# Who rounds and who subtracts: x and the second weight tile at the start of a fused decoder step, and the order of the first weight tile

## The chip, the cores and the metric

One core of a Trainium2 chip runs the kernel. The metric is the device time of one execution in microseconds (us); lower is better. Times before are the median of three timed runs; one further execution was profiled, and its trace is what the rows below come from.

## What is computed

One decoder layer is run for a prompt of 512 tokens and a sample group of 8 x 4 tokens, model width 1024. All work is in float32. The part that matters here is the first product of the layer, the input projection of all 544 tokens:

```python
h = jnp.einsum('bld,de->ble', x, w_in)          # x: (.., 1024), w_in: (1024, 5632)
rq, rk, rv, rg, mq, mk, mv, ga, gb = jnp.split(h, cuts, axis=-1)
# retention over rq, rk, rv, rg; MoBA attention over mq, mk, mv; gates ga, gb
y = merged @ w_out
x = layer_norm(ALPHA * x + y, ln1_g, ln1_b)
x = layer_norm(ALPHA * x + hier_moe(x, ...), ln2_g, ln2_b)
```

Retention, attention, the gated merge and the mixture of experts follow; none of their code is changed.

## The kernel before

The kernel writes out the instruction stream of each engine by hand (TensorE, VectorE, ScalarE, GpSimd, and SyncE, which issues most DMAs); they meet only at semaphores, with waits like `pe.wait_ge(s_xs, q + 1)`. An engine takes its own stream in order, so a wait holds up all that stands behind it on that engine.

A float32 product is made of three products of parts. A value is rounded to the type `fp32r` (the high part), and the difference is kept as the low part, also `fp32r`. `split_products` (L742) adds high weight x high x, high weight x low x and low weight x high x into the same accumulator. So every operand must be split before TensorE can use it: one rounding copy, then one subtraction.

x stands transposed in `xT`, 8 blocks of 128 model columns by 544 tokens. ScalarE loads it in XQ = 4 pieces of two blocks each (L1222, semaphores `s_xT`), then issues small loads: the identity, the page table, `bm`, and the parameters `gng`, `wr` and `br` (L1224 to L1229). SyncE loads the first four weight tiles of 128 x 1024 into `w_ring` (L548 to L551); tile 1 waits until x piece 2 has landed, and tiles 2 and 3 and the constants `cst` follow it. Later tiles refill the ring as VectorE has split the ones before (L554).

VectorE (from L1579) splits weight tile 0 into `w_hi[0]`, `w_lo[0]` (`split_weights`, L1572: L1575 rounds, L1577 subtracts), then for each piece of x rounds it into `xa_hi` (L1583) and subtracts into `xa_lo` (L1584, semaphore `s_xs`), then splits weight tile 1. After that it splits tile n + 2 once TensorE is through tile n (semaphore `s_proj`), and copies transposed results.

TensorE runs `group(i, True)` for i = 0, 1 in a hardware loop (L830): eight weight tiles, for each 2 halves of 272 tokens x 8 blocks x 3 products = 48 products into two accumulator banks, half 0 to the end and then half 1 (`project_split`, L749). In the first tile half 0 waits for each piece of x (L752). ScalarE copies each finished tile to `stage` (L1240, in a loop), GpSimd copies it on, and TensorE transposes it one tile later (`turn`, L778). GpSimd first copies the 32 sample columns of x (L1459, semaphore `s_xsr`). "Token-major" groups behind that (`row_group`) use x as the stationary operand.

Of the kernel before, what the change touches and what calls it, by code (L numbers as in the profile page):

```python
# [26 lines left out]
F32 = mybir.dt.float32  # L27
# [3 lines left out]
ALU = mybir.AluOpType  # L31
ACT = mybir.ActivationFunctionType
AX = mybir.AxisListType.X

P = 128
D = 1024
KD = D // P
NP, NS = 512, 32
T = NP + NS
HALF = T // 2  # L40
# [109 lines left out]
def hybrid_step(nc, xT_d, x_d, w_tiles, w_out_d, w_router, b_router, b_merge, gn_g, ln1_g, ln1_b, ln2_g, ln2_b,  # L150
# [3 lines left out]
    with ExitStack() as ctx:  # L154
# [3 lines left out]
        def sem(name):  # L158
            return ctx.enter_context(nc.semaphore(name))
# [30 lines left out]
        xT = tile3(XT, KD, T)  # L190
# [12 lines left out]
        xa_hi, xa_lo = under(0, [("xa_hi", [P, KD, T]), ("xa_lo", [P, KD, T])])  # L203
# [112 lines left out]
        s_trd = sem("token_major_written")  # L316
        s_row_w = sem("token_major_rows_written")
        s_rows = sem("token_major_rows_projected")
        s_xsr = sem("sample_x_copied")
        s_fmc = sem("feature_major_copied")  # L320
        s_kst = sem("k_stored")
        s_out = sem("outputs_stored")
        s_hi = sem("weights_high_parts")
        s_xs = sem("x_piece_split")
        s_sp = sem("weights_split")
        s_kdec = sem("retention_keys_scaled")
        s_qs = sem("sample_queries_spread")
# [197 lines left out]
        def _(sp):  # L525
# [21 lines left out]

            for j in range(4):  # L548
                if j == 1:
                    sp.wait_ge(s_xT[XQ - 2], 16)  # L550
                sp.dma_start(w_ring[:, j, :], w_tile(j)).then_inc(s_w[j], 16)  # L551
            sp.dma_start(cst[:, P:NCONST], const_d[:, P:NCONST]).then_inc(s_cst, 16)

# [6 lines left out]
                refill(i)  # L560
            sp.wait_ge(s_id, 32)
            sp.wait_ge(s_xs, XQ)
            sp.wait_ge(s_xsr, 1)
            key_pages(0)
            for i in range(3, 7):
                for j in range(4):
# [169 lines left out]
        def _(pe):  # L736
# [9 lines left out]
                mm(out, w_hi[b][:, w], x_lo[:, k_x, cols], start=False, stop=False)  # L746
                return mm(out, w_lo[b][:, w], x_hi[:, k_x, cols], start=False, stop=stop)  # L747

            def project_split(b, bank, half, x_hi, x_lo, first=False):  # L749
                for k in range(KD):  # L750
                    if first and k % (KD // XQ) == 0:
                        pe.wait_ge(s_xs, k // (KD // XQ) + 1)  # L752
                    m = split_products(ps[:, bank, 0:HALF], b, k, x_hi, x_lo, k,
                                       slice(half * HALF, (half + 1) * HALF), k == 0, k == KD - 1)
                return m
# [2 lines left out]
            pe.sem_inc(s_tr, 2)  # L758
            pe.sem_inc(s_gu, 1)

            def group(i, token_major):
                for j in range(4):
                    n = 4 * i + j
                    pe.wait_ge(s_sp, n + 1)
                    if token_major:
                        pe.wait_ge(s_pev, n + 1)
                    else:
                        pe.wait_ge(s_pev, n - 11)
                        pe.wait_ge(s_row_w, rows_written(RG, 4) if j % 2 == 0 else rows_written(MV, 1))
                    project_split(j % 2, 2 * (j % 2), 0, xa_hi, xa_lo, first=j == 0 and token_major)  # L770
                    project_split(j % 2, 2 * (j % 2) + 1, 1, xa_hi, xa_lo).then_inc(s_proj, 1)
                    if token_major:
                        if j > 0:
                            turn(n - 1, j - 1)
                if token_major:
                    turn(4 * i + 3, 3)
# [10 lines left out]
            def row_group(g):  # L787
                banks = ROW_BANKS[g]
                for j in range(4):
                    n = 4 * g + j  # L790
                    pe.wait_ge(s_sp, n + 1)
                    w = (w_hi[j % 2][:].rearrange("p (k n) -> p k n", k=2), w_lo[j % 2][:].rearrange("p (k n) -> p k n", k=2))
                    for t in range(4):
                        if j == 0:
                            if g == RV and t < 2:
                                pe.wait_ge(s_pev, 2 + 7)
                            elif g == RV and t == 2:
                                pe.wait_ge(s_pev, 2 + 8)
                            elif g == RG and t < 3:
                                pe.wait_ge(s_trd, 2 + (7, 8, 8)[t])  # L800
                            elif g == RG and t == 3:
                                pe.wait_ge(s_row_w, rows_written(RV, 0))
                            elif g == MV:
                                pe.wait_ge(s_row_w, (rows_written(RV, 2), rows_written(RV, 3), rows_written(RV, 4),
                                                     rows_written(RG, 0))[t])
                        out = ps[:, banks[t], :]
                        for u in range(2):
                            k = 2 * j + u
                            hi, lo = xa_hi[:, k, t * P:(t + 1) * P], xa_lo[:, k, t * P:(t + 1) * P]
                            mm(out, hi, w[0][:, u, :], start=k == 0, stop=False)  # L810
                            mm(out, hi, w[1][:, u, :], start=False, stop=False)  # L811
                            m = mm(out, lo, w[0][:, u, :], start=False, stop=k == KD - 1)  # L812
                        if j == 3:
                            m.then_inc(s_rows, 1)
                    if j == 1:
                        if g == RV:
                            pe.wait_ge(s_xsr, 1)
                        if g == RV:
                            pe.wait_ge(s_trd, 2 + 7)
                        else:  # L820
                            pe.wait_ge(s_row_w, rows_written(RV, 1) if g == RG else rows_written(RG, 1))
                    if j % 2 == 1:
                        for u in range(4):
                            k = 2 * (j - 1) + u
                            m = mm(ps[u * NS:(u + 1) * NS, banks[4], :], x_s[:, k, :],
                                   w_ring[:, j - 1 + u // 2, u % 2 * 512:(u % 2 + 1) * 512],
                                   start=j == 1, stop=j == 3, skip_group_check=True)
                    m.then_inc(s_proj, 1)

            with pe.Fori(0, 2) as i:  # L830
                group(i, True)
            for g in ROW_GROUPS:
                row_group(g)
            with pe.Fori(5, 7) as i:
# [384 lines left out]
        def _(act):  # L1219
# [4 lines left out]
            act.dma_start(ident, const_d[:, 0:P]).then_inc(s_id, 16)  # L1224
            act.dma_start(pt_i[:], page_table).then_inc(s_id, 16)
            act.dma_start(bm[:], b_merge).then_inc(s_par, 16)
            act.dma_start(gng, gn_g.partition_broadcast(P)).then_inc(s_par, 16)
            act.dma_start(wr[:], w_router).then_inc(s_par, 16)
            act.dma_start(br[:], b_router.partition_broadcast(P)).then_inc(s_par, 16)  # L1229
# [220 lines left out]
        def _(pool):  # L1450
# [3 lines left out]
            pool.sem_inc(s_idle, 1)  # L1454
            pool.sem_inc(s_ovd, 1)

            for q in range(XQ):
                pool.wait_ge(s_xT[q], 16)
            pv.tensor_copy(x_s, xT[:, :, NP:T]).then_inc(s_xsr, 1)  # L1459

            with pool.Fori(0, 2) as i:
                for j in range(4):
# [100 lines left out]
        def _(dve):  # L1563
# [15 lines left out]
            split_weights(0, 0, 16, 0, s_sp)  # L1579
            for q in range(XQ):  # L1580
                k = slice(q * KD // XQ, (q + 1) * KD // XQ)
                dve.wait_ge(s_xT[q], 16)
                ch.link(v.tensor_copy(xa_hi[:, k, :], xT[:, k, :]))  # L1583
                v.tensor_tensor(xa_lo[:, k, :], xT[:, k, :], xa_hi[:, k, :].bitcast(F32), ALU.subtract  # L1584
                                ).then_inc(s_xs, 1)
            split_weights(1, 1, 16, 1, s_sp)
            with dve.Fori(0, 2) as i:
                for j in range(4):
                    n = 4 * i + j
# [562 lines left out]
```

## Time and profile before

| what | us |
|---|---|
| timed runs, median of 3 (lowest, highest) | 650.89 (650.85, 651.5) |
| profiled execution, its own time | 648.7 |
| span of its trace, first to last instruction | 646.8 |
| TensorE busy in the span | 603.8 |
| VectorE, ScalarE, GpSimd busy | 304.4, 146.5, 71.0 |

In the rows, PE is TensorE's products, PEld its weight loads, DVE VectorE, ACT ScalarE, POOL GpSimd, SP SyncE; a q behind the name is the engine's DMA queue. L745 is line 745 of the kernel. "out<-in" names the tensors; the brackets at the end of a line tell how long the engine had been idle and what released it. Ends of products are modelled, so the distance of two starts tells the pace and the printed duration does not.

### The profile page before, as it was taken

What the parts mean: (1) busy time and instruction counts of PE and PEld (TensorE: products, weight loads), DVE (VectorE), ACT (ScalarE), POOL (GpSimd) and SP (SyncE); (2) the same over time, 40 slices, a digit from 0 to 9 for tenths busy, and PEclk for the clock granted to TensorE, in tenths of its full rate; (3) what the DMA queues carried; (4) which work ended last, traced back from release to release, by engine and by line L of the source; (5) the groups of instructions that cost most, each with busy time, mean ns of one, the idle gap of its engine ahead of it and who ended that gap; (6) DMA issues with size and microseconds to landing.
All of it is one profiled execution on the core that took longest, in us unless ns stands there. A gap on an engine that the chain in (4) does not pass through costs nothing.

```text
span 646.8 us, 10452 instructions
## 1 busy us (share of the span) xinstructions
PE 603.8 (93%) x4204; PEld 483.6 (75%) x4204; DVE 304.4 (47%) x596; ACT 146.5 (23%) x301; POOL 71.0 (11%) x75
## 2 busy tenths in 40 slices
PE   3999999999998999899999999999987799999984
PEld 2999777789985665699999999988876455555431
DVE  6343443455327678534344555465468122222237
ACT  0010010310036445710002121222020222323222
POOL 0010500300023000000000000000001233222115
PEclk9999999999999999999999999999979899999998
DMA  8624131135606618222334320199276899999865
GB/s 311 254 66 145 56 126 65 66 140 195 206 1 184 183 57 243 70 71 93 131 111 151 131 66 21 78 377 416 92 295 250 312 401 419 417 415 414 329 238 222
DMA packets 46382, 126.37 MB, mean 195 GB/s; under 512 B 6305, under 2 KB 19745, under 8 KB 42114
## 3 DMA queue, kind: packets, MB, share of 16 engines
q1 hardware_dynamic: 40288, 114.10, 48.2%
q0 software_dynamic: 4752, 8.93, 3.8%
q10 hardware_dynamic: 1298, 2.73, 1.1%
q8 instruction: 31, 0.51, 0.3%
q14 instruction: 13, 0.11, 0.1%
HBM read 116.49 MB, written 17.43 MB: 207 GB/s over the span
## 4 chain that ended last, share of the span: by engine, by line
PE 83%; DVE 9%; ACT 3%; DMA 3%; issue 2%; SPq 0%; POOLq 0%; DVEq 0%; ACTq 0%
PE ps L747 10%; PE ps L745 10%; PE ps L746 9%; PE ps L1143 9%; PE ps L740 6%; PE ps L1158 5%; PE ps L810 4%; PE ps L812 3%; PE ps L811 3%; PE ps L1018 2%; PE ps L1019 2%; PE ps L1017 2%; PE ps L1083 2%; PE ps L1085 2%; PE ps L1084 2%
## 5 line engine op out<-in xcount | busy, mean ns | idle before, releaser
L745 PE MATMUL ps<-xa_hi,w_hi 128*128 128x272 f32 x512 | 149.1, 291 | 12.1 <-DVE xa_lo L1584 11.2
L747 PE MATMUL ps<-xa_hi,w_lo 128*128 128x272 f32 x512 | 148.5, 290 | 0.0
L746 PE MATMUL ps<-xa_lo,w_hi 128*128 128x272 f32 x512 | 147.8, 289 | 0.0
L745 PEld LDWEIGHTS ps<-xa_hi,w_hi 128*128 128x128 f32 x512 | 96.9, 189 | 14.2 <-issue 11.7
L1575 DVE CAST w_hi<-w_ring 128x1024 fp32r<-128x1024 f32 x50 | 35.9, 717 | 139.7 <-PE ps L747 68.8
L746 PEld LDWEIGHTS ps<-xa_lo,w_hi 128*128 128x128 f32 x512 | 97.0, 189 | 0.0
L747 PEld LDWEIGHTS ps<-xa_hi,w_lo 128*128 128x128 f32 x512 | 96.8, 189 | 0.0
L1577 DVE TENSOR_TENSOR w_lo<-w_ring,w_hi 128x1024 fp32r<-128x1024 f32 x50 | 62.9, 1258 | 1.7
L1143 PE MATMUL ps<-arena,work 128*64 128x256 f32 x416 | 53.1, 392 | 2.2 <-ACT work L1411 2.2
L1516 POOL DMA_INDIRECT work<-x_rows,idx_i x13 | 13.3, 1026 | 323.8 <-DVE idx_i L1989 295.5
L1143 PEld LDWEIGHTS ps<-arena,work 128*64 128x64 f32 x416 | 31.5, 141 | 17.0 <-ACT work L1411 2.7
L810 PE MATMUL ps<-w_hi,xa_hi 128*128 128x512 f32 x96 | 38.4, 400 | 0.0
L812 PE MATMUL ps<-w_hi,xa_lo 128*128 128x512 f32 x96 | 37.9, 395 | 0.0
L811 PE MATMUL ps<-w_lo,xa_hi 128*128 128x512 f32 x96 | 37.7, 393 | 0.0
L2029 DVE COPY work<-ps 128x512 f32<-128x512 f32 x31 | 20.0, 686 | 36.5 <-PE ps L1158 36.5
L1019 PE MATMUL ps<-o_parts,w_lo 128*128 128x272 f32 x128 | 36.9, 288 | 0.0
L1018 PE MATMUL ps<-o_parts,w_hi 128*128 128x272 f32 x128 | 36.9, 288 | 0.0
L1017 PE MATMUL ps<-o_parts,w_hi 128*128 128x272 f32 x128 | 36.9, 288 | 0.0
L1352 ACT ACTIVATE scratch<-ps,bm 128x544 f32<-128x544 f32 x16 | 11.5, 716 | 110.4 <-PE ps L747 110.4
L2023 DVE TENSOR_TENSOR work<-work,ps 128x128 f32<-128x128 f32 x16 | 4.6, 288 | 52.6 <-ACT work L1416 52.6
L740 PEld LDWEIGHTS ps<-cst,work 128*128 128x128 f32 x120 | 13.3, 140 | 20.0 <-issue 20.0
L1158 PE MATMUL ps<-arena,work 128*64 128x512 f32 x104 | 27.1, 605 | 0.4 <-ACT work L1420 0.4
(303 smaller groups left out, 963.3 us busy)
## 6 DMA issues: line engine op xcount, KB each, us to landing
w_ring<-w_tiles SPq DMA_DIRECT2D x52, 512.0 KB, 3.6
arena<-experts SPq DMA_DIRECT2D x26, 1024.0 KB, 14.5
arena<-experts SPq DMA_DIRECT2D x26, 512.0 KB, 17.3
arena<-kT_pool SPq DMA_DIRECT2D x16, 256.0 KB, 3.1
out<-arena SPq DMA_DIRECT2D x4, 1024.0 KB, 6.1
arena<-v_pool SPq DMA_DIRECT2D x16, 256.0 KB, 3.0
arena<-token_rows SPq DMA_DIRECT2D x8, 512.0 KB, 7.0
arena<-w_out SPq DMA_DIRECT2D x5, 512.0 KB, 4.4
```

Of the source, the lines that this page charges most:

```text
L740: return nc.tensor.transpose(out, in_, ident[0:rows, 0:rows])
L745: mm(out, w_hi[b][:, w], x_hi[:, k_x, cols], start=start, stop=False)
L746: mm(out, w_hi[b][:, w], x_lo[:, k_x, cols], start=False, stop=False)
L747: return mm(out, w_lo[b][:, w], x_hi[:, k_x, cols], start=False, stop=stop)
L810: mm(out, hi, w[0][:, u, :], start=k == 0, stop=False)
L811: mm(out, hi, w[1][:, u, :], start=False, stop=False)
L812: m = mm(out, lo, w[0][:, u, :], start=False, stop=k == KD - 1)
L1017: mm(out, w_hi[w_buf(m)][:, w], o_r[:, hi + k, cols], start=k == 0, stop=False)
L1018: mm(out, w_hi[w_buf(m)][:, w], o_r[:, lo + k, cols], start=False, stop=False)
L1143: m = mm(ps[s * CAP:(s + 1) * CAP, 2 + u, 0:2 * P], xgT[:, u, k, s * CAP:(s + 1) * CAP], wgu(slots[s], k), start=k == 0, stop=k == KD - 1)
L1158: m = mm(ps[s * CAP:(s + 1) * CAP, 4 + 2 * u + half, :], hidT[:, u, s * CAP:(s + 1) * CAP], wd(slots[s], half), start=True, stop=True)
L1577: v.tensor_tensor(w_lo[b][:], w_ring[:, j, :], w_hi[b][:].bitcast(F32), ALU.subtract).then_inc(done, 1)
```

## The change

ScalarE gets the rounding of the four pieces of x and of weight tile 1; VectorE keeps the subtractions and the whole of tile 0. For its first weight tile TensorE takes each piece of x for both halves at once, into two banks in turn: four products of the high parts, four with the low weights, four with the low x, each kind behind its own semaphore. SyncE issues weight tile 1 after x piece 1 rather than piece 2. ScalarE issues the loads of `gng`, `wr` and `br` behind its roundings. GpSimd copies the sample columns after the four pieces are split rather than when they have landed, and counts on `s_xs`. The two groups of TensorE are written out instead of looped. The token-major groups stay as they are but for the name of a semaphore.

```diff
@@ SyncE
             for j in range(4):
                 if j == 1:
-                    sp.wait_ge(s_xT[XQ - 2], 16)
+                    sp.wait_ge(s_xT[1], 16)
                 sp.dma_start(w_ring[:, j, :], w_tile(j)).then_inc(s_w[j], 16)
...
             sp.wait_ge(s_xs, XQ)
-            sp.wait_ge(s_xsr, 1)
+            sp.wait_ge(s_xs, XQ + 1)
@@ TensorE
-            def project_split(b, bank, half, x_hi, x_lo, first=False):
+            def project_split(b, bank, half, x_hi, x_lo):
                 for k in range(KD):
-                    if first and k % (KD // XQ) == 0:
-                        pe.wait_ge(s_xs, k // (KD // XQ) + 1)
...
+            def first_tile():
+
+                def part(x_, w_, q, start, stop):
+                    for k in range(q * KD // XQ, (q + 1) * KD // XQ):
+                        for half in range(2):
+                            m = mm(ps[:, half, 0:HALF], w_[0][:, k * P:(k + 1) * P],
+                                   x_[:, k, half * HALF:(half + 1) * HALF], start=start and k == 0, stop=stop and k == KD - 1)
+                    return m
+
+                pe.wait_ge(s_hi, 1)
+                for q in range(XQ):
+                    pe.wait_ge(s_xr, q + 1)
+                    part(xa_hi, w_hi, q, True, False)
+                    pe.wait_ge(s_sp, 1)
+                    part(xa_hi, w_lo, q, False, False)
+                    pe.wait_ge(s_xs, q + 1)
+                    m = part(xa_lo, w_hi, q, False, True)
+                m.then_inc(s_proj, 1)
+
             def group(i, token_major):
                 for j in range(4):
                     n = 4 * i + j
+                    if isinstance(n, int) and n == 0:
+                        first_tile()
+                        continue
...
-            with pe.Fori(0, 2) as i:
-                group(i, True)
+            group(0, True)
+            group(1, True)
@@ ScalarE
             act.dma_start(bm[:], b_merge).then_inc(s_par, 16)
+            for q in range(XQ):
+                k = slice(q * KD // XQ, (q + 1) * KD // XQ)
+                act.wait_ge(s_xT[q], 16)
+                A(xa_hi[:, k, :], xT[:, k, :], ACT.Identity).then_inc(s_xr, 1)
+            act.wait_ge(s_w[1], 16)
+            act.wait_ge(s_hi, 1)
+            A(w_hi[1][:], w_ring[:, 1, :], ACT.Identity).then_inc(s_hi, 1)
             act.dma_start(gng, gn_g.partition_broadcast(P)).then_inc(s_par, 16)
@@ GpSimd
-            for q in range(XQ):
-                pool.wait_ge(s_xT[q], 16)
-            pv.tensor_copy(x_s, xT[:, :, NP:T]).then_inc(s_xsr, 1)
+            pool.wait_ge(s_xs, XQ)
+            pv.tensor_copy(x_s, xT[:, :, NP:T]).then_inc(s_xs, 1)
@@ VectorE
             split_weights(0, 0, 16, 0, s_sp)
             for q in range(XQ):
                 k = slice(q * KD // XQ, (q + 1) * KD // XQ)
-                dve.wait_ge(s_xT[q], 16)
-                ch.link(v.tensor_copy(xa_hi[:, k, :], xT[:, k, :]))
+                dve.wait_ge(s_xr, q + 1)
                 v.tensor_tensor(xa_lo[:, k, :], xT[:, k, :], xa_hi[:, k, :].bitcast(F32), ALU.subtract
                                 ).then_inc(s_xs, 1)
-            split_weights(1, 1, 16, 1, s_sp)
+            dve.wait_ge(s_hi, 2)
+            v.tensor_tensor(w_lo[1][:], w_ring[:, 1, :], w_hi[1][:].bitcast(F32), ALU.subtract).then_inc(s_sp, 1)
```

## Rows read from the trace of the kernel before

**Rows 1.** The page, part 1: busy time, share of the span, instructions.

```profile
PE 603.8 (93%) x4204; PEld 483.6 (75%) x4204; DVE 304.4 (47%) x596; ACT 146.5 (23%) x301; POOL 71.0 (11%) x75
```

**Rows 2.** TensorE's waits, 0 to 60 us: waited for, us in total, times, longest.

```profile
PE ps L745 <- DVE xa_lo L1584: 11.2, 4, 9.7
```

**Rows 3.** VectorE in order of time: start us, us, line, operation [idle before].

```profile
5.67 0.69 DVE L1575 CAST w_hi<-w_ring 128x1024 fp32r<-128x1024 f32 x1 [5.67 <-DMA w_ring<-w_tiles]
6.39 1.23 DVE L1577 TENSOR_TENSOR w_lo<-w_ring,w_hi 128x1024 fp32r<-128x1024 f32 x1
...
8.29 1.29 DVE L1584 TENSOR_TENSOR xa_lo<-arena,xa_hi 128x1088 fp32r<-128x1088 f32 x1
...
14.30 1.29 DVE L1584 TENSOR_TENSOR xa_lo<-arena,xa_hi 128x1088 fp32r<-128x1088 f32 x1
...
16.23 1.23 DVE L1577 TENSOR_TENSOR w_lo<-w_ring,w_hi 128x1024 fp32r<-128x1024 f32 x1
```

**Rows 4.** TensorE in order of time, first tile and start of the second.

```profile
9.73 0.56 PE L745 MATMUL ps<-xa_hi,w_hi 128*128 128x272 f32 x1 [9.73 <-DVE xa_lo L1584]
10.09 0.43 PE L746 MATMUL ps<-xa_lo,w_hi 128*128 128x272 f32 x1
...
11.00 0.43 PE L747 MATMUL ps<-xa_hi,w_lo 128*128 128x272 f32 x1
...
13.68 0.39 PE L745 MATMUL ps<-xa_hi,w_hi 128*128 128x272 f32 x1 [0.24 <-DVE xa_lo L1584]
...
16.37 0.29 PE L747 MATMUL ps<-xa_hi,w_lo 128*128 128x272 f32 x1
16.50 0.29 PE L745 MATMUL ps<-xa_hi,w_hi 128*128 128x272 f32 x1
...
19.50 0.29 PE L745 MATMUL ps<-xa_hi,w_hi 128*128 128x272 f32 x1
```

**Rows 5.** ScalarE and its DMA queue (ACTq) in order of time, to 20 us.

```profile
3.90 0.36 ACTq L1226 DMA_DIRECT2D bm<-b_merge  x1
...
6.13 1.28 ACT L1240 ACT_TABLE_LOAD   x1 [6.13 <-issue]
19.70 0.62 ACT L1240 ACTIVATE scratch<-ps 128x544 f32<-128x544 f32 x1 [12.29 <-PE ps L747]
```

**Rows 6.** The four loads of x: issue ns and starts, us to landing.

```profile
L1222 ACTq DMA_DIRECT2D arena<-xT x4: 412/455/657, 0.7 to 2.1; - x4
...
DMA to landing us min/median/max: 5.1/6.4/7.8
```

**Rows 7.** SyncE's queue, 7 to 8.5 us: issue of the second weight tile.

```profile
8.50 0.33 SPq L551 DMA_DIRECT2D w_ring<-w_tiles  x1
```

**Rows 8.** ScalarE in order of time, 253 us: a rounding of one weight tile.

```profile
253.71 1.06 ACT L1303 ACTIVATE w_hi<-w_ring 128x1024 fp32r<-128x1024 f32 x1 [1.02 <-PE ps L926]
```

**Rows 9.** DMA issues, 8 to 8.5 us: KB each, us to landing.

```profile
w_ring<-w_tiles SPq DMA_DIRECT2D x1, 512.0 KB, 6.0
```

**Rows 10.** Busy by window: PE, PEld, DVE, ACT, POOL, PEclk, DMA share, GB/s.

```profile
11.00:11.50 0.50, 0.43 (x2) 0.10 (x1) 0.50 (x1) 0.00 (x0) 0.00 (x0) 1.00 0.04 8
```

**Rows 11.** The page, part 6: weight tiles, KB each, median us to landing.

```profile
w_ring<-w_tiles SPq DMA_DIRECT2D x52, 512.0 KB, 3.6
```

**Rows 12.** GpSimd in order of time, 10 us: the sample columns of x.

```profile
10.12 0.39 POOL L1459 COPY arena<-arena 128x256 f32<-128x256 f32 x1 [9.70 <-DMA arena<-xT]
```

**Rows 13.** Busy by window, columns as in rows 10: two later stretches.

```profile
480.00:484.00 4.00, 4.00 (x30) 3.92 (x29) 2.58 (x13) 1.56 (x3) 0.00 (x0) 0.50 1.01 422
...
504.00:508.00 4.00, 3.09 (x16) 1.77 (x18) 0.00 (x0) 2.14 (x3) 0.99 (x1) 0.61 0.95 355
```

**Rows 14.** VectorE's waits, 0 to 60 us, columns as in rows 2.

```profile
DVE w_hi L1575 <- DMA w_ring<-w_tiles: 5.7, 1, 5.7
```

**Rows 15.** VectorE in order of time, 33 us: the fifth weight tile's rounding.

```profile
33.75 0.67 DVE L1575 CAST w_hi<-w_ring 128x1024 fp32r<-128x1024 f32 x1
```

**Rows 16.** DMA issues, 10.7 to 11.2 us: weight tile 4, us to landing.

```profile
w_ring<-w_tiles SPq DMA_DIRECT2D x1, 512.0 KB, 12.7
```

More of the change, by code:

```diff
@@ L318, in hybrid_step @@
         s_rows = sem("token_major_rows_projected")
-        s_xsr = sem("sample_x_copied")
         s_fmc = sem("feature_major_copied")
@@ L323, in hybrid_step @@
         s_hi = sem("weights_high_parts")
-        s_xs = sem("x_piece_split")
+        s_xr = sem("x_piece_rounded")
+        s_xs = sem("x_pieces_split_and_sample_x_copied")
         s_sp = sem("weights_split")
@@ L769, in group @@
                         pe.wait_ge(s_row_w, rows_written(RG, 4) if j % 2 == 0 else rows_written(MV, 1))
-                    project_split(j % 2, 2 * (j % 2), 0, xa_hi, xa_lo, first=j == 0 and token_major)
+                    project_split(j % 2, 2 * (j % 2), 0, xa_hi, xa_lo)
                     project_split(j % 2, 2 * (j % 2) + 1, 1, xa_hi, xa_lo).then_inc(s_proj, 1)
@@ L816, in row_group @@
                         if g == RV:
-                            pe.wait_ge(s_xsr, 1)
+                            pe.wait_ge(s_xs, XQ + 1)
                         if g == RV:
```

## The prediction

> **What bounds the kernel now.** The page's totals come first: TensorE is busy 603.8 us of a 646.8 us span [rows 1], so an edit to the other engines counts only where TensorE stands still for them. The next view is TensorE's waits in the first 60 us: one entry carries nearly all of it, 11.2 us in 4 waits for the low part of x [rows 2]. The third is the order of time from 5 to 20 us. There VectorE works without a break: it rounds and subtracts the first weight tile (from 5.67 us), then rounds and subtracts each of the four pieces of x, ending at 14.30 + 1.29 = 15.59 us, and only then the second weight tile, done at 16.23 + 1.23 = 17.46 us [rows 3]. TensorE takes its first product at 9.73 us, 0.15 us after the first low piece (8.29 + 1.29 = 9.58), and has to stop for each later piece. The last six products of half 0 end the stretch (the sixth starts at 16.37), all 24 of half 1 follow from 16.50, and the second tile starts at 19.50 [rows 4]. That is the place: TensorE is fed by one engine that does two jobs, and half 1 is done only after half 0 has waited for all four pieces. Meanwhile ScalarE has issued its DMAs, loaded its table at 6.13 us and sits idle 12.29 us until 19.70 [rows 5].
>
> **The change part by part.**
>
> *Rounding x on ScalarE.* The first x load is issued at 0.7 us, the last at 2.1, and they land 5.1, 6.4 (median) and 7.8 us later [rows 6], so the pieces land at about 5.8, 7.2, 8.5 and 9.9 us; the third agrees with SyncE, which waits for it and goes on at 8.50 [rows 7]. ScalarE is free of its first seven DMA issues at 3.90 + 0.36 = 4.26 us. The table load stands at 6.13, 13 us ahead of the activation it belongs to, so it doesn't sit behind that activation's wait; 0.34 us after the last issue, as before, gives 4.60 + 1.28 = 5.88 us [rows 5]. One rounding on ScalarE of 128x1024 takes 1.06 us [rows 8], so a piece of 1088 columns takes about 1.13. The pieces are rounded at 7.0, 8.3, 9.6 and 11.0 us (each from the later of its landing and the end of the one before).
>
> The Trainium skill, ScalarE: Activation LUTs, section Rules for kernel authors, speaks against this: plain arithmetic belongs on VectorE. The trace agrees on the price of one tile, 1.06 us on ScalarE against 0.69 on VectorE [rows 3, 8]; by the rule the five moved roundings would lose 5 x 0.37 = 1.9 us, and by the rows they lose nothing, since ScalarE's time here is idle.
>
> *VectorE only subtracts.* It is done with the first weight tile at 7.62 us as now. Four subtractions of 1.29 us follow [rows 3]: 8.9, 10.2, 11.5, 12.8 us; each high piece is there in time (7.0, 8.3, 9.6, 11.0), so this line ends 2.8 us earlier than 15.59.
>
> *The second weight tile.* SyncE now issues it after piece 1, at about 7.2 us, not at 8.50 [rows 7]. From issue to landing it took 6.0 us here [rows 9], and in the middle of that, 11.0 to 11.5 us, the DMA engines were used at 0.04 [rows 10], after the many small packets of the three parameter loads that ScalarE had queued. Those are now issued behind the roundings. Median over the kernel is 3.6 us [rows 11]. So it lands between 10.8 and 13.2 us; the nearer row is 3.6 plus some sharing with the last x piece, about 11.5. Then ScalarE rounds it (to 12.6, or 14.3 at the late end) and VectorE subtracts in 1.23 us: ready at 14.0, or 15.5 at the late end. GpSimd's copy of the sample columns moves from 10.12 us to behind the last piece, beside this subtraction; it takes 0.39 us [rows 12], so if the two exclude each other the ready time is at most 15.9. An earlier second tile could also hold up the last piece of x: 512 KB ahead of it are worth some 1.3 us at the pace at which the x pieces land (544 KB every 1.35 us), which moves the last low piece from 12.8 to at most 14.1 us.
>
> *The new order of the first tile.* 48 products as now, no loads added, but both halves take each piece, high part first. The first can start when x piece 0 is rounded: 7.0 + 0.15 = 7.15 us, against 9.73. What then counts is the pace. In the first stretch one product follows another every 0.2275 us ((11.00 - 10.09) / 4, the first step 0.36), later every 0.125 ((19.50 - 16.50) / 24) [rows 4]: TensorE's lower clock level (1.2 GHz) and its higher (2.4 GHz), although the profile's clock column reads 1.00 there too [rows 10]. The faster pace is first seen at 13.68, 3.95 us after the first product. Two other slow stretches tell how long it may last: 480 to 484 us, fully busy and granted 0.50 all through, and 504 to 508, mean 0.61, which is 3.1 us at 0.50 [rows 13]. I take 4.4 us: a little above 3.95, because one row shows more than 4.0. In 4.4 us go 1 + (4.4 - 0.36) / 0.2275 = 18.8 products, and the other 29.2 take 3.65 us: 8.05 us in all, and the first tile ends at 15.2 us. By 3.1 us it ends at 14.6, by 6.0 at 15.9. No product waits for data at this pace: piece 0's low part is wanted at 9.2 (there 8.9), the last low part at about 14.7 (there by 12.8 to 14.1), and the second tile at 15.2 (there 14.0, late end 15.9).
>
> *The rest.* The first two groups are written out for TensorE rather than looped. No row of before prices that apart; the nearest is the first pass of the loop, where every instruction is new to TensorE as well and the step is 0.125 us [rows 4], so I cost it at nothing. ScalarE's copy of tile 0 comes after its three parameter issues (about 1.1 us at the 0.36 us of the issue shown) and perhaps one more table load (1.28 us) [rows 5], so at some 15 to 17 us; its reader on TensorE comes only after tile 1, at about 21 us, and that slack covers it. Without the cover TensorE would wait the difference.
>
> *Sum.* The second tile starts at 15.2 in place of 19.50: 4.3 us, between 3.6 and 4.9 for the pace alone. What follows is released by semaphores relative to TensorE and shifts with it. Against the profiled execution's own 648.7 us (span 646.8) that is 644.4; that execution lies 2.2 us under the median of the timed runs, 650.89, so the prediction is 650.89 - 4.3 = 646.6 us.
>
> **The rivals.**
>
> *The second tile comes late.* If the idle stretch of the DMA engines was not the parameter loads' doing, the tile lands as now at 8.50 + 6.0 = 14.5 us [rows 7, 9]; rounding and subtracting end at 16.8, with GpSimd's copy 17.2. Gain 2.3, time 648.6. For it: tiles 1 to 3 and the constants all stood issued and nothing moved. Against: the small packets end just before.
>
> *TensorE stays slow for the whole first tile.* 7.15 + 0.36 + 47 x 0.2275 = 18.2 us, gain 1.3, time 649.6. The kernel's rows show no slow stretch that long under full load, but the new order changes bank with every product, which no stretch shown here does. The Trainium skill, TensorE: Matmul & The Clock Gate, section "A second HAM failure mode: psum-queue depth-cycling", describes a kernel that cycles through banks and falls back to the slow clock; by that rule this rival's 649.6 is the time, and no row here bears it out.
>
> *ScalarE starts late.* If the new table load stands behind the wait for piece 0, the first rounding ends at 5.8 + 1.28 + 1.13 = 8.2, TensorE starts at 8.35 and the change does less than it says: gain 3.1, time 647.8.
>
> *The gain is used up later.* In the first 60 us VectorE waits for a weight transfer only once, for the first [rows 14]. The next tile with a transfer that hardly moves is number 4: issued at about 10.8 it lands 12.7 us later, 23.5 [rows 16], and is split at 33.75 [rows 15], after the change 29.5. Six microseconds would have to go before it costs anything; then the time is 650.9.
>
> *Slower.* Products to alternating banks could each show what is now hidden behind the next one: 0.29 us long but 0.125 apart [rows 4]. At 0.165 us for 47 changes that is 7.8 us, an end at 23.0, 3.5 later than now: 654.4. It turns the gain into a loss from 4.3 / 47 = 0.09 us a change on. Against it: from 16.37 to 16.50 half 0 gives way to half 1, another bank, at the usual step of 0.13.
>
> **How the numbers follow.** Forecast 0.60 (646.6, its own range 645.9 to 647.4), late second tile 0.14, slow throughout 0.08, late ScalarE 0.07, used up 0.07, slower 0.04. A difference of 0.2%, 1.3 us, is about what a measurement of this kernel can tell from none. Faster by more: 0.60 + 0.14 + 0.07 + half of the slow case = 0.85; within: the other half and the used-up case, 0.11; slower 0.04. The range reaches from 645.4, half a microsecond under the forecast's own lower end, to 649.6; left out are the last two cases, half of the slow one and a little of the forecast's own tails.
>
> **What would show it.** Five roundings of 1.05 to 1.13 us on ScalarE, the first at about 5.9; four subtractions on VectorE without a break from 7.62 to 12.8; TensorE's first product at 7.2 and its 49th at 15.2 with no wait for low parts in between; the second tile's load landing before 13.2; every later stage shifted by the same amount. Wrong, if TensorE waits ahead of tile 1, if products in the first tile stand further apart than 0.125 us once the fast pace is reached, or if the shift shrinks between 20 and 60 us.

## The result and the profile after

The changed kernel took 644.75 us (median of 5, 644.24 to 645.41) against 650.89 us (median of 5, 648.82 to 651.54) of the kernel before: a ratio of 0.9908, 95% interval 0.9889 to 0.9927, so 4.8 to 7.2 us less, 6.1 by the medians. The prediction, 646.6 us with a range from 645.4, had the sign and the place, but the time lies 0.65 us below its range. The profiled execution tells another size: its own time is 645.41 us and its span 643.6, 3.2 under the 646.8 of before. Why these two differ is what most of the experiments are about.

The first tile after, in order of time (start us, us, engine, line, operation, count, idle time before it and what ended it); the rows answer to [rows 3 to 5, 8, 12]:

```profile
5.72 0.69 DVE L1601 CAST w_hi<-w_ring 128x1024 fp32r<-128x1024 f32 x1 [5.72 <-DMA w_ring<-w_tiles]
5.90 1.11 ACT L1250 ACTIVATE xa_hi<-arena 128x1088 fp32r<-128x1088 f32 x1
...
7.16 1.25 PE L764 MATMUL ps<-xa_hi,w_hi 128*128 128x272 f32 x4 [7.16 <-ACT xa_hi L1250]
7.25 1.11 ACT L1250 ACTIVATE xa_hi<-arena 128x1088 fp32r<-128x1088 f32 x1 [0.24 <-DMA arena<-xT]
7.60 4.89 DVE L1609 TENSOR_TENSOR xa_lo<-arena,xa_hi 128x1088 fp32r<-128x1088 f32 x4
...
10.00 1.11 ACT L1250 ACTIVATE xa_hi<-arena 128x1088 fp32r<-128x1088 f32 x1 [0.29 <-DMA arena<-xT]
10.02 1.11 PE L764 MATMUL ps<-xa_hi,w_hi 128*128 128x272 f32 x4
...
11.53 1.06 ACT L1253 ACTIVATE w_hi<-w_ring 128x1024 fp32r<-128x1024 f32 x1 [0.42 <-DMA w_ring<-w_tiles]
...
12.55 0.39 POOL L1485 COPY arena<-arena 128x256 f32<-128x256 f32 x1 [12.12 <-DVE xa_lo L1609]
12.62 1.40 DVE L1612 TENSOR_TENSOR w_lo<-w_ring,w_hi 128x1024 fp32r<-128x1024 f32 x1
12.73 0.86 PE L764 MATMUL ps<-xa_hi,w_hi 128*128 128x272 f32 x4
13.43 0.66 PE L764 MATMUL ps<-xa_hi,w_lo 128*128 128x272 f32 x4
...
15.43 0.66 PE L764 MATMUL ps<-xa_lo,w_hi 128*128 128x272 f32 x4
15.93 0.29 PE L745 MATMUL ps<-xa_hi,w_hi 128*128 128x272 f32 x1
16.13 0.63 ACT L1267 ACTIVATE scratch<-ps 128x544 f32<-128x544 f32 x1 [3.54 <-PE ps L764]
```

Three engines now share the work: ScalarE rounds from 5.90, VectorE subtracts from 7.60 to 12.49 without a break, and TensorE has no bracket of idle time after its first product at 7.16. Groups of four products start 0.9 us apart at first and 0.5 us later; the change of pace lies in the group at 12.73. The second tile starts at 15.93 us, before at 19.50 [rows 4]. TensorE's waits in the first 60 us (waited for, us in total, times, longest) say the same; the 11.2 us in four waits [rows 2] have become one, for the first piece:

```profile
PE ps L764 <- ACT xa_hi L1250: 7.2, 1, 7.2
PE ps L740 <- ACT scratch L1267: 0.2, 1, 0.2
```

On the page TensorE is as busy as before and VectorE and ScalarE have swapped 3.4 against 4.4 us [rows 1]:

```profile
PE 604.2 (94%) x4204; PEld 484.7 (75%) x4204; DVE 301.0 (47%) x591; ACT 150.9 (23%) x305; POOL 71.0 (11%) x75
```

So the first tile ran in the order worked out and ended 3.57 us earlier in this trace, where 4.3 had been forecast, yet the timed gain is larger.

### The profile page after: what moved, and what is told of

Its sections match the earlier page's. It is cut to its first block, busy times and chain, and to the rows that moved or that the text cites. A ratio compares the mean times of both kernels' runs of the same rounds, so it can differ in the third digit from the quotient of the medians.

```text
span 643.6 us, 10433 instructions
## 1 busy us (share of the span) xinstructions
PE 604.2 (94%) x4204; PEld 484.7 (75%) x4204; DVE 301.0 (47%) x591; ACT 150.9 (23%) x305; POOL 71.0 (11%) x75
## 4 chain that ended last, share of the span: by engine, by line
PE 83%; DVE 7%; DMA 4%; ACT 3%; issue 2%; SPq 0%; POOLq 0%; DVEq 0%; ACTq 0%
PE ps L747 9%; PE ps L745 9%; PE ps L746 9%; PE ps L1163 9%; PE ps L740 6%; PE ps L1178 4%; PE ps L830 4%; PE ps L832 3%; PE ps L831 3%; PE ps L1038 3%; PE ps L1039 3%; PE ps L1037 2%; PE ps L1103 2%; PE ps L1104 2%; PE ps L1105 2%
## 5 line engine op out<-in xcount | busy, mean ns | idle before, releaser
L745 PE MATMUL ps<-xa_hi,w_hi 128*128 128x272 f32 x496 | 143.4, 289 | 0.9 <-DVE o_parts L1791 0.9
L747 PE MATMUL ps<-xa_hi,w_lo 128*128 128x272 f32 x496 | 143.3, 289 | 0.0
L746 PE MATMUL ps<-xa_lo,w_hi 128*128 128x272 f32 x496 | 142.7, 288 | 0.0
L745 PEld LDWEIGHTS ps<-xa_hi,w_hi 128*128 128x128 f32 x496 | 93.4, 188 | 2.1 <-issue 2.0
L746 PEld LDWEIGHTS ps<-xa_lo,w_hi 128*128 128x128 f32 x496 | 93.4, 188 | 0.0
L747 PEld LDWEIGHTS ps<-xa_hi,w_lo 128*128 128x128 f32 x496 | 93.2, 188 | 0.0
L1379 ACT ACTIVATE scratch<-ps,bm 128x544 f32<-128x544 f32 x16 | 11.5, 716 | 110.4 <-PE ps L747 110.4
```

Source lines behind the costliest of these rows:

```text
L745: mm(out, w_hi[b][:, w], x_hi[:, k_x, cols], start=start, stop=False)
```

## Experiments

The milestone that most of them use is the start of ScalarE's copy of tile 0, which TensorE's last product of that tile releases (19.70 in [rows 5], 16.13 after), some 0.2 us after the second tile's first product. Every time is compared with that of the kernel before on the same chip; on the three chips of the experiments its medians are 648.98, 650.7 and 649.34 us.

### More executions of the kernel before

Three runs are the kernel before without any edit, one has TensorE's first two groups written out:

```diff
-            with pe.Fori(0, 2) as i:
-                group(i, True)
+            group(0, True)
+            group(1, True)
```

The first unchanged one:

> The kernel before, unchanged, to see more of its executions. Theory (slow start): in most executions TensorE stays at its lower clock level well past 13.68 us, because the first tile feeds it with pauses; the profiled execution of before was one of the luckier ones. Then the executions fall into two groups, near 648.8 and near 651 us, and a profile of the longer kind has its second weight tile start 1.5 to 2.5 us later than 19.50 us, with product steps near 0.23 us past 16.5 us. Rival (later stages): the 2.2 us between the groups arise after the first tile; then the second tile starts at 19.5 us within 0.2 in either kind.

Measured: 648.41 to 652.09 us over 12 executions, median 650.06, beside 35 more from 647.94 to 651.94 (median 648.98). The executions scatter over some 4 us. Its trace, by TensorE's product rows of the first tile and ScalarE's copy:

```profile
15.80 0.60 PE L745 MATMUL ps<-xa_hi,w_hi 128*128 128x272 f32 x1 [0.24 <-DVE xa_lo L1584]
16.20 0.43 PE L746 MATMUL ps<-xa_lo,w_hi 128*128 128x272 f32 x1
...
17.33 0.43 PE L745 MATMUL ps<-xa_hi,w_hi 128*128 128x272 f32 x1
18.01 0.34 PE L745 MATMUL ps<-xa_hi,w_hi 128*128 128x272 f32 x1
18.44 0.28 PE L745 MATMUL ps<-xa_hi,w_hi 128*128 128x272 f32 x1
...
20.88 0.63 ACT L1240 ACTIVATE scratch<-ps 128x544 f32<-128x544 f32 x1 [13.32 <-PE ps L747]
```

L745 comes every third product: 0.68 us apart (17.33 to 18.01) is the slow pace, 0.37 the fast. The fast pace comes at about 18.1 us here, at 13.68 in the trace that the prediction rests on [rows 4], and tile 0 ends 1.2 us later. Yet this execution is as short as the predicted-from one (648.66 us, span 646.8): it is still 1.1 us behind at 224 us and no longer at 613, so a later stage gave back what the start lost, and the start alone doesn't explain the scatter.

> The kernel before, with TensorE's first two groups written out instead of looped, nothing else. Slow start and my prediction (written out costs nothing): 650.9 us within 0.5. Rival (the extra gain over the prediction comes from the loop that is gone): 648.8 us or less, and the second to eighth tiles start earlier by that much in the profile.

Measured: 649.36 us, ratio to before 1.0009 (0.9994 to 1.0024): no difference that these runs can tell (0.4 us less to 1.6 more), so the written-out groups are not where the gain comes from. Its first tile is that of before and gives one more sample of the start:

```profile
20.95 0.63 ACT L1240 ACTIVATE scratch<-ps 128x544 f32<-128x544 f32 x1 [13.43 <-PE ps L747]
```

> The kernel before, for one more look at its first tile. So far its second tile started at 19.50 in one trace and at 20.7 in another, by how long the slow pace lasted. Theory (base): the later start is the usual one: 20.2 us or more here. Rival: 19.5 within 0.2, and the extra gain over the prediction is not in the first tile.

> The same as the run before it: theory 20.2 us or more, rival 19.5 within 0.2.

Measured: one execution each, 651.74 and 651.34 us. The copy of tile 0 in the first and, below it, in the second of them:

```profile
21.59 0.62 ACT L1240 ACTIVATE scratch<-ps 128x544 f32<-128x544 f32 x1 [14.02 <-PE ps L747]
```

```profile
19.23 0.43 PE L745 MATMUL ps<-xa_hi,w_hi 128*128 128x272 f32 x1
19.83 0.29 PE L745 MATMUL ps<-xa_hi,w_hi 128*128 128x272 f32 x1
20.20 0.29 PE L745 MATMUL ps<-xa_hi,w_hi 128*128 128x272 f32 x1
...
21.52 0.63 ACT L1240 ACTIVATE scratch<-ps 128x544 f32<-128x544 f32 x1 [13.99 <-PE ps L747]
```

Both have the slow pace up to about 19.7 us, about ten microseconds after their first product. In five traces of this first tile the second tile starts at 19.50, 20.68, 20.75, 21.39 and 21.32 us, mean 20.73. The one with which I worked is the earliest.

It is the odd one in another row too. There the DMA engines were used at 0.04 from 11.0 to 11.5 us [rows 10], which I put down to the three parameter loads. In the four other traces these loads stand in the same place, and from 11 to 12 us the DMA engines were used at 0.83 to 1.06; weight tile 1 landed at 12.8 to 13.4 us there, not at 14.5.

### The changed kernel again

> The changed kernel, unchanged, against more executions of the kernel before. Theory (base): my working was right in its size, 4.3 us, and the base was wrong: 650.89 is a high median of three executions that scatter from 648 to 652. Then before has a median near 649.0 and this one 644.7, a difference of 4.0 to 5.0 us; the second weight tile starts at 14.8 to 16.3 us. Rival (the change gives more than its first tile): the difference stays at 5.7 us or more.

Measured: 645.1 us (643.23 to 645.98, six executions) against 650.7 (648.55 to 653.67, 23), ratio 0.9914 (0.9889 to 0.994). The difference of medians, 5.6 us, is just under the rival's 5.7 and over the theory's 5.0; the interval, 3.9 to 7.2 us, holds both, and before had a median of 650.7 on this chip, not 649.0, so this half of the theory isn't borne out here (on the other two chips it was 648.98 and 649.34). The first tile:

```profile
11.90 0.77 PE L764 MATMUL ps<-xa_lo,w_hi 128*128 128x272 f32 x4
12.50 0.67 PE L764 MATMUL ps<-xa_hi,w_hi 128*128 128x272 f32 x4
...
15.50 0.29 PE L745 MATMUL ps<-xa_hi,w_hi 128*128 128x272 f32 x1
15.70 0.63 ACT L1267 ACTIVATE scratch<-ps 128x544 f32<-128x544 f32 x1 [3.03 <-PE ps L764]
```

The fast pace comes at about 12.2 us, 5.0 after the first product; in the first trace at about 13.1, 5.9 after it. Second tile at 15.50 and 15.93, mean 15.7: 5.0 us before the mean of the kernel before. What follows is not shorter: from the copy of tile 0 to the end of the span the five traces with the old first tile take 627.1, 625.9, 627.5, 628.2 and 627.9 us, the two of the changed kernel 627.5 and 628.4. Both of these are the longest execution of their run, though (645.41 and 645.98 us), so a shorter remainder in the others isn't excluded.

### Products of a constant tile ahead of x

```diff
+            pv.memset(scratch[:, 2560:2688], 1.0).then_inc(s_kdec, 1)     # GpSimd
...
+            pe.wait_ge(s_kdec, 1)                                          # TensorE, before its first tile
+            for _ in range(48):                                            # 34, 22 with the changed kernel
+                mm(ps[:, 7, 0:P], scratch[:, 2560:2688], scratch[:, 2560:2688], start=True, stop=True)
```

The later waits on `s_kdec` count one more. With the kernel before:

> The kernel before, with 48 products of a constant tile on TensorE while it waits for x. Slow start: the first tile runs at the faster pace in every execution; its end is still set by VectorE's last subtraction (15.6 us) plus 30 products, so the second tile starts at 19.4 us, the median falls to 648.3 to 648.8 us and the spread of the executions to under 1 us. Later stages: the median stays at 650.9 within 0.4, the profile shows the same 19.4 us.

Measured: 650.07 us (646.43 to 651.74), ratio 1.0004 (0.9987 to 1.0022). The trace came out as expected, the times did not: every product of the first tile ran at the fast pace and the second tile started at 19.58 us, 1.2 us before the mean of the five traces, but the time did not fall and the scatter did not shrink.

```profile
19.58 0.29 PE L745 MATMUL ps<-xa_hi,w_hi 128*128 128x272 f32 x1
...
19.78 0.62 ACT L1243 ACTIVATE scratch<-ps 128x544 f32<-128x544 f32 x1 [12.30 <-PE ps L747]
```

The trace shows why one execution may be long all the same. The window from 202 to 206 us (us, busy time of PE, PEld, DVE, ACT, POOL, granted clock, DMA share, GB/s), of this kernel and, below it, of before:

```profile
202.00:206.00 4.00, 3.73 (x18) 3.73 (x19) 2.79 (x7) 0.04 (x1) 0.52 (x1) 0.57 0.83 244
```

```profile
202.00:206.00 4.00, 3.40 (x26) 2.92 (x26) 3.81 (x10) 1.10 (x4) 0.49 (x1) 1.00 0.71 242
```

The granted clock is 0.57 in the first, mostly the lower level, and 1.00 in the second, though TensorE had been busy alike in the 2 us ahead of it (1.37 and 1.34 us), and the next copy in that stage comes 1.7 us later than in before. In the same window the first unedited run and the written-out one read 1.00 too; the two single executions of before, 651.74 and 651.34 us long, read 0.75 and 0.76. So such stretches come and go behind the first tile; what brings them is not shown. My expectation of a narrow scatter was wrong: the first tile is not all that scatters.

With the changed kernel, 34 and then 22 products:

> The changed kernel, with 34 products of a constant tile on TensorE ahead of the first piece of x. Slow start: all 48 products of the first tile run at the faster pace, wait for data, and the second tile starts when its low part is done, at 14.0 us in place of 15.93; median 642.9 us (644.75 less 1.9). Rival (the products of the first tile are held back by data or by the alternation of banks, not by the clock): second tile at 15.5 us or later, median 644.4 or more.

> The changed kernel, with 22 products of a constant tile on TensorE ahead of the first piece of x, so few that they are done by 7.4 us. Slow start: the first tile runs at the faster pace or nearly so, waits for data, and the second tile starts at 14.0 to 14.6 us; the median is 1.3 to 1.9 us under that of the changed kernel. Rival (the time is set elsewhere, by data or later stages): second tile no earlier than 15.5, median within 0.5 of the changed kernel's.

Measured: with 34, 647.63 us, ratio 0.9979 (0.996 to 0.9999); with 22, 644.89 us, ratio 0.9915 (0.9888 to 0.9942). I had taken too little time for one product of the constant tile (0.28 and 0.36 us each, and each stands as two records in the rows): x starts behind the 34 at 10.67 us, behind the 22 at 8.87, and with the 34 the second tile starts at 16.77, later than without them. The rows with the 22 show what the alternation of banks costs:

```profile
1.06 8.05 PE L760 MATMUL ps<-scratch 128*128 128x128 f32 x44 [1.06 <-POOL scratch L1484]
8.87 0.75 PE L767 MATMUL ps<-xa_hi,w_hi 128*128 128x272 f32 x4
9.45 0.67 PE L767 MATMUL ps<-xa_hi,w_lo 128*128 128x272 f32 x4
9.96 0.66 PE L767 MATMUL ps<-xa_lo,w_hi 128*128 128x272 f32 x4
...
14.46 0.66 PE L767 MATMUL ps<-xa_lo,w_hi 128*128 128x272 f32 x4
14.96 0.29 PE L745 MATMUL ps<-xa_hi,w_hi 128*128 128x272 f32 x1
```

The first four take 0.58 us, the 44 behind them 0.125 us each (four in 0.50), with no wait and no fall of the pace: alternating banks don't slow the products. Data didn't hold the first tile of the changed kernel back either, since TensorE waits for none after 7.16 us there; the slow pace of its start did. The second tile starts at 14.96, 0.5 to 1.0 us earlier than without the constant products, but TensorE starts x 1.7 us later, and the time is that of the changed kernel within its interval, not the 1.3 to 1.9 us less that I had expected. It is no better version.

### One part alone

Only the new order, all roundings on VectorE (ScalarE's five are gone, `v.tensor_copy(xa_hi[:, k, :], xT[:, k, :]).then_inc(s_xr, 1)` stands ahead of each subtraction, tile 1 is split as before):

> The changed kernel with every rounding back on VectorE, the new order of the first tile kept. If both parts are needed: VectorE's line ends as before, at 17.46 us with the second tile's low part, and that is when the second tile starts, 17.5 us; median 2.5 to 3.0 under before (2.0 against the profiled start of 19.50, more against slower starts). Rival (the order is the whole of it): second tile at 16.0, median 4.3 under before.

Measured: 646.76 us, ratio 0.9949 (0.9932 to 0.9966). The last products before the second tile, and its start:

```profile
15.84 0.66 PE L764 MATMUL ps<-xa_lo,w_hi 128*128 128x272 f32 x4
16.12 1.30 DVE L1596 TENSOR_TENSOR w_lo<-w_ring,w_hi 128x1024 fp32r<-128x1024 f32 x1
...
17.47 0.39 PE L745 MATMUL ps<-xa_hi,w_hi 128*128 128x272 f32 x1 [0.97 <-DVE w_lo L1596]
```

As worked out: TensorE stops for VectorE's last subtraction, 17.47 us. The order alone brings 3.3 us by the ratio (3.9 by the medians).

Only the roundings, with the old order in tile 0:

```diff
-                    if isinstance(n, int) and n == 0:
-                        first_tile()
-                        continue
...
+                    project_split(j % 2, 2 * (j % 2), 0, xa_hi, xa_lo, first=isinstance(n, int) and n == 0)
```

> The changed kernel with TensorE's old order in the first tile (half 0 to its end, waiting for the low part of each piece, then half 1). If both parts are needed: the first product comes at 9.0 us and then none waits for long; with 5 us at 0.2275 us a product the second tile starts at 17.2 us, 1.3 later than in the changed kernel; median 3.0 us under before. Rival (VectorE's line was the whole of it): the second tile starts at 16.0 or earlier, median 4.3 under before.

Measured: 651.51 us, ratio 1.0013 (0.9994 to 1.0032). Neither expectation: TensorE's first product came at 13.15 us.

```profile
12.54 0.47 ACTq L1255 DMA_DIRECT2D br<-b_router  x1
...
13.15 0.57 PE L745 MATMUL ps<-xa_hi,w_hi 128*128 128x272 f32 x1 [13.15 <-ACTq L1256]
```

It is released by ScalarE's queue, not by data. `act.sem_inc(s_pev, 2)`, by which ScalarE lets TensorE use the accumulators, stands behind the three parameter loads, and these now stand behind the roundings. The changed kernel's own `first_tile` doesn't wait for that signal, and its second tile, which does, comes later than 13 us; so the same move is harmless there and costs four microseconds here. With the signal ahead of the roundings:

> The roundings alone once more, now with ScalarE's signal that the accumulators are free (a plain increment that stands behind the parameter loads in its stream) moved ahead of the roundings. In the first try TensorE's old first tile waited for that signal until 13.1 us. If both parts are needed: the first product comes at 9.0 us, the second tile starts at 16.5 to 17.5 us, some 1 to 1.5 us later than in the changed kernel, and the median lies 3 us under before. Rival (VectorE's line was the whole of it): second tile at 16.0 or earlier.

Measured: 645.66 us against 649.34, ratio 0.9943 (0.9925 to 0.9962). The first product comes at 9.05, and the fast pace at about 13.5:

```profile
9.05 0.57 PE L745 MATMUL ps<-xa_hi,w_hi 128*128 128x272 f32 x1 [9.05 <-DVE xa_lo L1608]
...
17.18 0.29 PE L745 MATMUL ps<-xa_hi,w_hi 128*128 128x272 f32 x1
17.38 0.63 ACT L1266 ACTIVATE scratch<-ps 128x544 f32<-128x544 f32 x1 [4.76 <-PE ps L747]
```

Second tile at 17.18. Each part alone brings it to about 17.3 (one trace each), both together to 15.7: both are needed, and they don't add up, because each removes a part of the same stop.

### The parameter loads back in front

```diff
             act.dma_start(bm[:], b_merge).then_inc(s_par, 16)
+            act.dma_start(gng, gn_g.partition_broadcast(P)).then_inc(s_par, 16)
+            act.dma_start(wr[:], w_router).then_inc(s_par, 16)
+            act.dma_start(br[:], b_router.partition_broadcast(P)).then_inc(s_par, 16)
             for q in range(XQ):
```

> The changed kernel with ScalarE's three parameter loads back ahead of its roundings. Two things are told apart for the second weight tile. If the small packets of these loads hold up what is queued after them: it lands after 14 us, its rounding on ScalarE starts there, and the second tile starts at 16.5 us or later. If the idle stretch of the DMA engines had another reason: the rounding starts at 12.8 us, right behind that of the last piece. In both the first rounding starts at 7.4 us in place of 5.9, TensorE's first product at 8.7, and the second tile at 16.5 to 17.3; median 1 to 1.5 us over the changed kernel.

Measured: 647.03 us, ratio 0.9969 (0.9956 to 0.9982), which leaves 1.2 to 2.9 us of the gain: 1.9 to 2.3 us over the changed kernel's medians on the other chips, where I had expected 1 to 1.5. Lines of the opening:

```profile
7.29 4.14 ACT L1253 ACTIVATE xa_hi<-arena 128x1088 fp32r<-128x1088 f32 x4
...
8.54 1.25 PE L764 MATMUL ps<-xa_hi,w_hi 128*128 128x272 f32 x4 [8.54 <-ACT xa_hi L1253]
...
14.55 1.06 ACT L1256 ACTIVATE w_hi<-w_ring 128x1024 fp32r<-128x1024 f32 x1 [3.13 <-DMA w_ring<-w_tiles]
...
15.65 1.23 DVE L1612 TENSOR_TENSOR w_lo<-w_ring,w_hi 128x1024 fp32r<-128x1024 f32 x1 [2.32 <-ACT w_hi L1256]
...
16.91 0.66 PE L764 MATMUL ps<-xa_lo,w_hi 128*128 128x272 f32 x4
...
17.41 0.29 PE L745 MATMUL ps<-xa_hi,w_hi 128*128 128x272 f32 x1
```

ScalarE is done with x at 11.43 and waits 3.13 us for the second weight tile, which lands at 14.5 us although SyncE issued it at about 7.6. In the changed kernel it was issued at 7.2 and landed at 11.5. The order alone, which also has the loads in front, issued it at 7.2 too, and it landed at 14.5; in the five other runs with the loads behind it landed at 11.6 to 12.4. So, issued at 7.2 to 7.6 us, the large load takes 7.0 to 7.3 us with the three small ones of another queue in front and 4.3 to 5.1 with them behind: they hold it up by some 2 to 3 us. They don't always: in the four further traces of the old first tile, with the small loads in front too, it was issued only at 8.5 to 8.7 us, took 4.3 to 4.7 (6.0 in the first trace) and landed earlier. By what they hold it up isn't shown: here the DMA engines did not stand idle meanwhile, they were used at 0.86 or more in every microsecond from 7 to 15, though from 10 to 11 us they moved 132 GB/s, in the changed kernel 369.

But this is not what delays TensorE. The tile's low part is done at 16.88, and the second tile starts at 17.41 right behind the products of the first, with no wait. It starts late because ScalarE issues the three loads ahead of its table load and first rounding (7.29 in place of 5.90), so TensorE's first product comes at 8.54 in place of 7.16, and because the slow pace lasted about 6.2 us in this execution. Of the 5.0 us at the second tile, 1.7 are lost.

## Why the prediction was right and wrong

*The stage and its prices: right.* The roundings ended at 7.0, 8.4, 9.7 and 11.1 us (worked out 7.0, 8.3, 9.6, 11.0), 1.11 us each; TensorE's first product came at 7.16 (7.15); VectorE's line ended at 12.49 (12.8); the second tile's low part was done at 14.02 (14.0). GpSimd's copy beside it took it from 1.23 to 1.40 us (1.22 in the two runs with constant products, where the copy was over by then), a price between nothing and the 0.39 that I had as a bound. TensorE waited for none of these.

*The pace: right, at the far end.* I took 4.4 us of slow pace and had 3.1 to 6.0 as bounds; it was 5.9 and 5.0, and the second tile started at 15.93 and 15.50, at the upper end of 14.6 to 15.9. The Trainium skill, TensorE: Matmul & The Clock Gate, section What you observe, says that the end of the slow start of back-to-back products varies by half a microsecond either way from run to run. The two traces of the changed kernel agree with it; the five of the old first tile, whose products come with pauses, differ by far more (3.95 to 10 us).

*The base: this is the step that failed.* The sum was "15.2 in place of 19.50", subtracted from the median of the timed runs. 19.50 belongs to an execution in which the fast pace came after 3.95 us. I read that row as the first tile's property and used it only for the length of the slow stretch after the change; the range allowed for no other start before. In four further traces the fast pace came 8.3 to 10 us after the first product, and the second tile started 1.2 to 1.9 us later. Against the mean, 20.73, the change brings 5.0 us and not 4.3: 1.2 more by the start before, 0.5 less by the start after (15.7 for 15.2). That the profiled execution lies 2.2 us under the median was no sign of its early start: the next trace of the same kernel lies as low, with the second tile at 20.68.

What may lie behind the scatter is in the rows too: the kernel before feeds its slow products in bursts of six with pauses between, and the fast pace came after 3.95 us once and after 8.3 to 10 us four times. After the change TensorE is fed without a pause from 7.16 on, and it rose after 5.0 and 5.9 us. In the other four edits that feed it without a pause it rose after about 4.1 (the order alone), 4.5 and 4.9 (the roundings alone) and 6.2 us (the loads in front). That steady feeding is what brings the rise earlier is argued from these traces, not shown by an edit that changes it alone.

*What stays open.* The medians differ by 6.1 and 5.6 us, the first tiles by 5.0. With 5.0 the sum gives 645.9 us, which lies inside the range, so the wrong base accounts for a part of the miss, and what the other 1.1 us are isn't known. The intervals, 4.8 to 7.2 and 3.9 to 7.2, hold 5.0, and the remainders of the spans show no further gain; with two traces of the changed kernel one can be neither shown nor excluded. Nor do the runs show that an earlier start always reaches the time: behind 48 constant products the old kernel's second tile started at 19.58, 1.2 us before the mean, and its median was no lower (0.8 us less to 1.4 more).

*The rivals.* The late second tile did not come: it landed at 11.5 us. With the loads in front it does land at 14.5, the rival's time, but TensorE, later itself, didn't wait for it. My reason against this rival, that the loads' packets made the idle stretch of the DMA engines, isn't borne out: four traces with the loads in the same place have no such stretch. The loads held up the tile without it, and only where it was issued early. Slow throughout the first tile, ScalarE late behind its table load (which stood at 4.57 us, ahead of the wait) and slower by alternating banks are refuted by the rows of the trace after and of the 22 constant products. Products that change bank every time run at 0.125 us here. The rule of bank cycling in the Trainium skill, TensorE: Matmul & The Clock Gate, section "A second HAM failure mode: psum-queue depth-cycling", which I cited with the second rival, finds nothing here. The gain was not used up: the shift of 3.57 us at tile 0 is 3.68 at the copy of the eighth tile (62.00 us) and 3.2 at the end of the span.

*What I had not seen.* The signal that ScalarE gives behind its parameter loads was moved past the roundings too. I had counted the loads and the table load on that queue, not the increment; in the changed kernel it was covered by luck of the order (13 us against 15.5), and in one experiment it cost the whole gain.

## What to carry to other kernels

A row of one trace is one execution's. Before subtracting it from a median of others, look at the same stage in a few more executions, and put both ends in the range: here two rows that the working leaned on, the early second tile and the idle DMA engines, stood in one trace of five. A start in which one engine rounds and subtracts for another is worth splitting over two engines together with an order that lets the consumer use each part as it comes; either half alone brings only part. When work is put ahead of something in an engine's stream, list all that stands behind it there, plain increments included.

## What the runs showed of the hardware

The same opening kept TensorE at its lower level (by the pace: 0.23 us for 272 columns, against 0.125) for 3.95 us in one execution and for 8.3 to 10 us in four others. Up to about 15.7 us its products came in bursts of six, some 1.7 us long, with pauses of 0.17 to 0.43 us between them in the four; in all four the fast pace came only after another 2.3 to 3.9 us of products without any pause. In six traces whose products came without a pause from the first on, it came after 4.1 to 6.2 us. The profile's clock column did not show it: it read 1.00 over the slow products [rows 10].

Three loads of small packets, together 418 KB, held up a load of 512 KB that another queue had issued behind them at 7.2 to 7.6 us: it took 7.0 and 7.3 us to land in two traces, and 4.3 to 5.1 in six with the small loads behind it. Issued at 8.5 to 8.7 us behind the same small loads it took 4.3 to 4.7 us in four traces and 6.0 in a fifth; in the four it landed earlier, though issued later (12.8 to 13.4 us against 14.5).
